# The fourth group of rows in a kernel's start: x ahead of the context, with a new order of the first head's parts

### What does this kernel compute?

```python
h_c = modulate(rms_norm(ctx, g_pre[layer]), shift_c, scale_c)
fc_in, fc_gate, qc, kc, vc, rc_gate = jnp.split(h_c @ w_in[layer], IN_SPLITS, axis=-1)
ret_c, st_fwd, st_bwd = bidirectional_retention(split_heads(qc) * QK_SCALE, split_heads(kc),
    split_heads(vc), decay_logit[layer], zero_state, zero_state)
h = modulate(rms_norm(x, g_pre[layer]), shift, scale)
f_in, f_gate, q, k, v, r_gate = jnp.split(h @ w_in[layer], IN_SPLITS, axis=-1)
q = axial_rotary(split_heads(q), row, col) * QK_SCALE
k = axial_rotary(split_heads(k), row, col)
ret, _, _ = bidirectional_retention(q, k, split_heads(v), decay_logit[layer], st_fwd, st_bwd)
y = jnp.concatenate([fourier_branch(f_in, f_gate, w_fourier[layer]),
                     gated_retention(ret, r_gate, ret_gn_gain[layer])], axis=-1) @ w_out[layer]
x_next = x + gate * rms_norm(y, g_post[layer])
```

### Which lines change?

Group 3 is now the last four tiles of x and group 4 the context, for the loads, the evictions and what waits for them. `FRONT` holds the same parts in another order. The first gate gets its own waits.

```diff
-GROUP_OF_X = [0, 1, 2, 4]
-CTX_GROUP = 3
+GROUP_OF_X = [0, 1, 2, 3]
+CTX_GROUP = 4
...
         def RG(h, tg):
             k = MAIN[b, "RG", h, tg]
+            if (b, h) == (0, 0):
+                x = GROUP_OF_X[tg]
+                q.wait_ge(("winr0a",), ("winr0b",), ("h0", x, ACT_EV[x][-1]), ("h1", x, 7))
             q.wait_ge(bank.take(k, "sg", b, h, tg))
...
-FRONT = [("SQ", 0), ("SQ", 1), ("RS", 0), ("SCL", 0), ("XT", 0), ("SQ", 2), ("SCL", 1), ("XT", 1), ("TAB",),
-         ("SQ", 3), ("RS", 1), ("SCL", 2), ("XT", 2), ("SCL", 3), ("XT", 3), ("ADA",), ("EV", 0), ("SQ", 4),
-         ("SQ", 5), ("RS", 2), ("CENTRE0",), ("SQ", 6), ("SQ", 7), ("RS", 3), ("SCL", 4), ("P", 0, 0), ("SCL", 5),
-         ("SCL", 6), ("P", 0, 1), ("SCL", 7), ("XT", 4), ("SQ", 8), ("P", 0, 2), ("SQ", 9), ("RS", 4), ("XT", 5),
-         ("XT", 6), ("XT", 7), ("EV", 1), ("RG", 0, 0), ("SCL", 8), ("SQ", 10), ("SCL", 9), ("P", 0, 3), ("SQ", 11),
-         ("P", 0, 4), ("P", 0, 5), ("SQ", 12), ("P", 0, 6), ("SQ", 13), ("XT", 8), ("XT", 9), ("RS", 5),
-         ("SCL", 10), ("SCL", 11), ("XT", 10), ("XT", 11), ("EV", 2), ("R", 0, 0), ("RS", 6), ("SCL", 12),
-         ("P", 0, 7), ("R", 0, 1), ("SQ", 14), ("RG", 0, 1), ("SQ", 15), ("RS", 7), ("P", 0, 8), ("SQ", 16),
-         ("X", 0, 0), ("QD", 0, 0), ("SCL", 13), ("SCL", 14), ("SCL", 15), ("SQ", 17), ("P", 0, 9), ("SQ", 18),
-         ("X", 0, 1), ("RS", 8), ("XT", 12), ("SCL", 16), ("SQ", 19), ("XT", 13), ("SCL", 17), ("QD", 0, 1),
-         ("XT", 14), ("P", 0, 10), ("XT", 15), ("EV", 3), ("RG", 0, 2), ("P", 0, 11), ("XT", 16), ("XT", 17),
-         ("RS", 9), ("SCL", 18), ("SCL", 19), ("R", 0, 2), ("XT", 18), ("XT", 19), ("EV", 4), ("CP", 0), ("CK", 0),
-         ("CEN", 1), ("CENB", 1), ("CV", 0), ("P", 0, 12), ("P", 0, 13), ("S0", 0), ("KV", 0, 0, 0),
-         ("ST", 0, 0, 0), ("X", 0, 2), ("KV", 0, 0, 1), ("ST", 0, 0, 1), ("P", 0, 14), ("P", 0, 15), ("R", 0, 3),
-         ("SC", 0, 0), ("PT", 0, 0), ("KV", 0, 0, 2), ("SC", 0, 1), ("PT", 0, 1), ("ST", 0, 0, 2), ("RG", 0, 3),
-         ("QD", 0, 2), ("X", 0, 3)]
+FRONT = [("SQ", 0), ("SQ", 1), ("SQ", 2), ("RS", 0), ("SQ", 3), ("SCL", 0), ("RS", 1), ("TAB",), ("XT", 0),
+         ("SCL", 1), ("XT", 1), ("SCL", 2), ("SCL", 3), ("XT", 2), ("XT", 3), ("ADA",), ("EV", 0), ("CENTRE0",),
+         ("SQ", 4), ("SQ", 5), ("SQ", 6), ("RS", 2), ("SCL", 4), ("SQ", 7), ("RS", 3), ("SCL", 5), ("P", 0, 0),
+         ("P", 0, 1), ("XT", 4), ("SQ", 8), ("XT", 5), ("SCL", 6), ("SQ", 9), ("P", 0, 2), ("XT", 6), ("SCL", 7),
+         ("RS", 4), ("XT", 7), ("EV", 1), ("RG", 0, 0), ("SQ", 10), ("P", 0, 3), ("SCL", 8), ("SQ", 11), ("RS", 5),
+         ("P", 0, 4), ("SCL", 9), ("R", 0, 0), ("XT", 8), ("SQ", 12), ("SQ", 13), ("SCL", 10), ("XT", 9),
+         ("P", 0, 5), ("P", 0, 6), ("SQ", 14), ("SCL", 11), ("SQ", 15), ("RS", 6), ("XT", 10), ("XT", 11),
+         ("EV", 2), ("RG", 0, 1), ("SQ", 16), ("P", 0, 7), ("SCL", 12), ("SQ", 17), ("XT", 12), ("RS", 7),
+         ("SCL", 13), ("RS", 8), ("P", 0, 8), ("XT", 13), ("SQ", 18), ("SCL", 14), ("P", 0, 9), ("SQ", 19),
+         ("XT", 14), ("SCL", 15), ("R", 0, 1), ("RS", 9), ("XT", 15), ("SCL", 16), ("SCL", 17), ("P", 0, 10),
+         ("EV", 3), ("P", 0, 11), ("RG", 0, 2), ("SCL", 18), ("XT", 16), ("XT", 17), ("SCL", 19), ("R", 0, 2),
+         ("XT", 18), ("XT", 19), ("EV", 4), ("P", 0, 12), ("X", 0, 0), ("P", 0, 13), ("X", 0, 1), ("X", 0, 2),
+         ("QD", 0, 0), ("CEN", 1), ("CP", 0), ("QD", 0, 1), ("KV", 0, 0, 0), ("CK", 0), ("CV", 0), ("SC", 0, 0),
+         ("P", 0, 14), ("S0", 0), ("P", 0, 15), ("QD", 0, 2), ("KV", 0, 0, 1), ("PT", 0, 0), ("CENB", 1),
+         ("ST", 0, 0, 0), ("R", 0, 3), ("ST", 0, 0, 1), ("RG", 0, 3), ("SC", 0, 1), ("X", 0, 3), ("KV", 0, 0, 2),
+         ("PT", 0, 1), ("ST", 0, 0, 2)]
```

### What did one profiled run look like?

One profiled execution on the slowest core, in us unless ns is written; L12 is line 12 of the kernel. 1 busy time (PEld: TensorE's weight loads), 2 busy tenths in 40 slices (PEclk: granted clock), 3 DMA queues, 4 the chain that ended last, 5 costly groups with the idle time before them and its releaser, 6 DMA issues.

```text
span 670.8 us, 13876 instructions; the slowest of 8 cores (659.6 to 670.8 us)
## 1 busy us (share of the span) xinstructions
PE 599.4 (89%) x4272; PEld 356.1 (53%) x4272; DVE 410.5 (61%) x826; ACT 357.2 (53%) x863; POOL 164.8 (25%) x401
## 2 busy tenths in 40 slices
PE   1238899989989999999999999999999999999993
PEld 0215466657547566544555455665656666544441
DVE  0334997686866853224788837577676762464666
ACT  2538945564544745445666556465665655354332
POOL 4002235324223335000112211432424325100000
PEclk9998999999989999999999999999999999999898
DMA  9999779890343118520899992003000007623863
GB/s 193 173 243 288 175 108 194 157 146 15 52 75 127 64 24 164 154 100 2 189 206 211 158 168 44 2 1 127 1 1 2 1 4 144 130 103 98 289 240 157
DMA packets 24515, 79.38 MB, mean 118 GB/s; under 512 B 3318, under 2 KB 7670, under 8 KB 23548
## 3 DMA queue, kind: packets, MB, share of 16 engines
q0 software_dynamic: 9344, 28.88, 27.2%
q1 hardware_dynamic: 15100, 49.62, 25.2%
HBM read 77.99 MB, written 25.17 MB: 154 GB/s over the span
## 4 chain that ended last, share of the span: by engine, by line
PE 70%; DVE 10%; DMA 9%; issue 5%; ACT 3%; POOL 1%; DVEq 0%; SPq 0%; ACTq 0%; POOLq 0%
PE ps L675 19%; PE ps L751 13%; PE ps L655 8%; PE ps L550 8%; PE ps L683 6%; DMA R<-w_ada 5%; DMA R<-x 5%; DVE R L1155 4%; DVE R L1163 3%; ACT R L977 3%; PE ps L703 2%; DVE R L1160 2%; PE ps L607 2%; PE ps L693 1%; PE ps L722 1%
## 5 line engine op out<-in xcount | busy, mean ns | idle before, releaser
L977 ACT ACTIVATE R<-ps 128x384 bf16<-128x384 f32 (+5 forms) x486 | 245.8, 537 | 260.9 <-PE ps L675 95.4
L675 PE MATMUL ps<-R 128*128 128x384 bf16 x1024 | 188.5, 332 | 12.8 <-DVE R L1155 7.0
L675 PEld LDWEIGHTS ps<-R 128*128 128x128 bf16 x1024 | 97.7, 99 | 76.0 <-issue 19.3
L1155 DVE TENSOR_TENSOR R<-R 128x1024 bf16<-128x1024 bf16 (+3 forms) x187 | 115.7, 655 | 19.4 <-ACT R L977 12.4
L751 PE MATMUL ps<-R 128*128 128x512 bf16 x512 | 117.8, 390 | 1.3 <-DVE R L1155 0.6
L1163 DVE SCALAR_TENSOR_TENSOR R<-R,ps 128x128 f32<-128x128 f32 x240 | 82.8, 346 | 56.5 <-PE ps L703 27.0
L1155 DVE TENSOR_TENSOR R<-ps,R 128x512 bf16<-128x512 f32 (+2 forms) x114 | 71.7, 649 | 64.6 <-POOL R L499 32.5
L507 POOL CAST R<-R 128x128 bf16<-128x128 f32 x240 | 73.0, 307 | 152.5 <-DVE R L1163 152.3
L977 ACT ACTIVATE R<-R 128x512 bf16<-128x512 bf16 (+7 forms) x163 | 95.6, 627 | 21.9 <-DMA R<-x 16.0
L751 PEld LDWEIGHTS ps<-R 128*128 128x128 bf16 x512 | 50.2, 100 | 62.6 <-issue 17.1
L1163 DVE SCALAR_TENSOR_TENSOR R<-ps,R 128x512 bf16<-128x512 bf16 (+1 forms) x64 | 64.8, 1013 | 5.8 <-PE ps L732 2.3
(11 more groups left out here) (73 smaller groups left out, 499.9 us busy)
## 6 DMA issues: line engine op xcount, KB each, us to landing
R<-x SPq DMA_DIRECT2D x48, 512.0 KB, 8.1
out<-R POOLq DMA_DIRECT2D x16, 512.0 KB, 13.3
out<-R SPq DMA_DIRECT2D x16, 512.0 KB, 3.4
R<-w_in POOLq DMA_DIRECT2D x5, 1024.0 KB, 17.9
R<-w_ada POOLq DMA_DIRECT2D x8, 512.0 KB, 22.8
R<-R SPq DMA_DIRECT2D x64, 64.0 KB
R<-w_out POOLq DMA_DIRECT2D x16, 256.0 KB, 5.8
R<-ctx SPq DMA_DIRECT2D x4, 512.0 KB, 18.6
```

The source lines that it names most:

```text
L675: ins = e.matmul(ps[k][:, 0:384], M.hT[:, ic, t * 128:(t + 1) * 128], W(ic, 1024 + h * 512, 1408 + h * 512), start=ic == 0, stop=ic == 7)
L977: return e.activation(out=out, in_=in_, func=func, **kw)
L1155: return e.tensor_tensor(out=out, in0=in0, in1=in1, op=op)
```

### How long did it take before?

| | |
|---|---|
| time, median of 2 runs | 674.87 us (674.47 to 675.26) |
| the profiled execution's own time | 672.5 us |
| its span, slowest core | 670.8 us (cores: 659.6 to 670.8) |
| PE busy | 599.4 us (89%) |
| DVE busy | 410.5 us (61%) |
| ACT busy | 357.2 us (53%) |
| POOL busy | 164.8 us (25%) |

### What was predicted before the run?

TensorE and VectorE were taken to share the bound ahead of about 100 us. TensorE 5.5 us late less 3.0 us won back left 2.5 us, given as 674.9 + 2.6 = 677.5 us; range 671 to 683 us.

### Faster or slower?

The kernel now needs 1.0% more time.

The changed kernel takes 678.17 us (median of 28 runs) against 670.91 us (27 runs) of the kernel before on the same chips: a ratio of 1.0103, 95% interval 1.007 to 1.0135, so about 6.9 us slower. That is inside the forecast range and the same way, but nearly three times the 2.6 us of the sum.

What follows compares the result with a forecast made beforehand.

Steps and rivals of the forecast that it cites:

- the 2.6 us of the sum: Whole kernel: the forecast slowdown, 674.9 to 677.5 us, from TensorE 5.5 us late less 3.0 us of later stops won back.
- the table would hold up the rotation: First rotation on VectorE: now stops until the sine table, issued at 55.0 us and needing 13.4 us, lands at 68.4 us.
- one that waits for nothing: First rotation in the kernel before: VectorE filled the time up to the table with tiles 10, 11 and group 2's eviction.
- The start of group 2's eviction: VectorE after the first rotation and tiles 10 and 11: eviction starts at 72.6 us, where it was 67.1.
- where I had put 0.6: Ahead of group 2's eviction: about 0.6 us until the transposes of tiles 10 and 11 are done.
- the way to a much slower kernel: TensorE's stop lowers its granted clock and the list's crowded tail adds stops: 690 us; slower by over 2% had 0.03.
- most of the later stops would be won back: TensorE's later stops in the first head: gets back 2.1 us on VectorE and 0.9 us on ScalarE.
- The idea of more slack: First head: rotations and their transposes come with more slack, so TensorE gets back most of its later stops, 3.0 us.
- x ahead of the context releases nothing: Projections of rows 12 to 15: still behind the last group's eviction, so their earlier rows by themselves release nothing.

### Why the prediction came out right, and where its sum failed

**The main cause.** The kernel became 1.03% slower (ratio 1.0103, 1.007 to 1.0135) because VectorE's first rotation now stands in its list ahead of the scaling of tiles 10 and 11, and stops there until the sine table has landed: 9.53 us of VectorE, 8.46 us of TensorE on core 4. Three runs show it. The changed kernel with only this entry put back behind the eviction of group 2 took 0.9979 (0.9946 to 1.0012) of the time before. The kernel before with only this entry moved up took 1.0144 (1.009 to 1.0198). The changed kernel, list untouched, with both tables loaded at the start took 0.9956 (0.9917 to 0.9994). So the entry is enough to make the loss, without it the slowest core loses nothing, and it costs only while the table is missing. With the tables at the start, putting the entry back even made the kernel slower (668.64 against 666.13 us). On the median core the entry is the larger part and not the whole: the changed kernel is 7.0 us behind there, and with the entry put back (on another chip) 2.3 us stay.

**That 677.5 us was forecast and 678.17 measured** is luck. The forecast stood on a median of two runs, 674.87 us, and over 27 runs the kernel before takes 670.91. This 4 us makes up for a forecast change that was 4.3 us too small: 2.6 us (2.5 in the sum itself) against 6.9.

**That the table would hold up the rotation** was right: forecast for 68.4 us, seen at 69.83 us (issue at 55.4, landing 14.3 us later). I took the rotation of the kernel before as one that waits for nothing, which holds for core 4; six of its eight cores already waited 0.5 to 1.9 us for this table. GpSimd's own row for this load is 547 ns long, and taken as the transfer it would have hidden the whole effect. The Trainium skill, "Perfetto Trace Analysis", section "DMA Instruction — SWDGE (GPSIMD)", says that the profiled end of such an instruction is the last descriptor's generation and not the end of the data's movement; by that rule the trace agrees, 0.55 us against 14.3. While the load was under way the DMA engines were busy throughout: from 50 to 60 us the core moved 331 GB/s at a DMA share of 1.00. That this is why it takes 14 us was not tested by itself. The Trainium skill, "DMA: Bandwidth & Descriptors", section "Where 436 GB/s comes from", gives about 358 GB/s as a core's limit on the memory side; the 331 GB/s of this stretch come near it.

**The start of group 2's eviction** was forecast 5.5 us late, at 72.6, and came 7.7 us late, at 74.77 (67.11 before). 1.4 us of the miss are the table. The other 0.8 us are VectorE's wait for the transposes of tiles 10 and 11: 1.46 us, where I had put 0.6 without a row for it. Ahead of group 1's eviction, at a granted clock of 1.00, the same wait was 0.86 us, so about 0.3 us are my estimate and 0.6 us go with TensorE's clock: it had done nothing for 8.5 us, the granted clock of 70 to 75 us was 0.50 (1.2 GHz), and the 16 transposes took 1.87 us instead of 1.27. The gate behind them took 2.60 us instead of 1.89. I had put the lower clock down as the way to a much slower kernel and left it out of the sum. The Trainium skill, "TensorE: Matmul & The Clock Gate", section "Why this matters for your kernels", advises against idle gaps between bursts of products for this reason; by that advice, the trace agrees.

**That most of the later stops would be won back** is the step that failed. I took 3.0 us off, the kernel before's 2.1 us of stops on VectorE ahead of the transposes of q and k and 0.9 us on ScalarE. From the eviction's start to the first output product of the scan, where both kernels have done the same parts, only 1.5 us came back: the delay on core 4 went from 7.7 to 6.1 us (110.23 to 116.36 us). On die 0 it went from 7.8 to 8.8 us down to 6.4 to 6.5. The old stops did go, but the new end of the list has others of the same size: 1.45 us ahead of the last transposes, since the last rotation follows four scan steps, 1.16 us on ScalarE, 1.40 us ahead of the first output product and 0.68 us ahead of the context's states, 4.7 us in all, where the kernel before has 5.6 us of stops over that stretch and I had looked at 3.0 of them. So the sum of 2.5 us was two misses in one direction: 2.2 us more going in, 1.5 us less coming back. The range of 671 to 683 us held since it had been left wide. The idea of more slack was not empty: on the median core the early entry costs 9.2 us in the old list, and in the new one 4.7 us (7.0 - 2.3, measured on different chips).

**That x ahead of the context releases nothing** was half the story. Swap and new list together, with the rotation put back, changed the time by nothing that can be measured (0.9979, 0.9946 to 1.0012) and made the median core 2.3 us later. With the old list the swap alone cost 0.35% of the time (ratio 1.0035, 1.0009 to 1.0061) and 5.7 us on the median core. The trace has a cause of that size: the context's projections then stop TensorE for 4.16 us on their own group's eviction and take 5.32 us instead of 3.66. I had asked only what becomes ready earlier, not what becomes ready later.

**What stays open.** The changed kernel with early tables came out faster than the kernel before, by 0.1 to 0.8%. How much of that is the new order and how much the tables' place was not tried: the kernel before with early tables was not run. On the median core it is 2.4 us slower, and its gain is one of the slowest core alone, which ends 1.6 us behind the median one instead of 7. Why single cores come late in the kernel before, and what the 2 to 3 us are that the rest of the change costs on the median core, is open too.

### What carries over to other kernels?

An engine that takes its work in order turns one early entry with a late operand into a stop for everything behind it. Before a part is moved up in such a list, look up when each of its operands lands (issue plus landing time, not the length of the issuing row), and either leave it behind work that is ready or issue the load earlier. Stops that disappear from one place of a retimed list should not be counted as won until the new list's own stops have been summed; and a stop of TensorE of several microseconds should be priced with the slower products right behind it. Where the time is that of the slowest core, look at the median core's span too: a change can cost there what single late cores hide.

### What did the runs show of the hardware?

A 512 KB load issued by GpSimd took 12.6 to 14.3 us to land while the x loads kept the DMA engines at a share of 1.0 (308 to 342 GB/s), and its 256 KB neighbour, issued 0.6 to 1.1 us earlier, 8.3 to 9.3 us. In the changed kernel TensorE came back from its stop (8.46 us on core 4, 7.31 on core 1) at the lower of its two levels: the granted clock of 70 to 80 us was 0.71 on core 4 and 0.80 on core 1, and 0.50 on core 4 from 70 to 75 us. With the rotation put back, a stop of 4.18 us stood beside a granted clock of 0.66 from 70 to 80 us, and the time stayed at 0.9979 of the kernel before. In the seven kernels that were compared with the kernel before, the delay at the first output product (1.7 to 8.4 us) and that of the median core's end (2.3 to 9.2 us) agree within 1 us.
